# Twenty row sums of a Strassen product moved from VectorE to GpSimd, inside the attention loop

## The chip, the cores and the metric

The kernel runs on one core of one Trainium2 chip. The metric is the device time in microseconds of one execution, the median of several runs. A core has five engines with queues of their own, each strictly in order: TensorE (PE, matmuls and transposes), VectorE (DVE), ScalarE (ACT), GpSimd (POOL) and SyncE (SP, here for DMA issues alone). They wait for each other by semaphores only.

## What is computed

One layer of a hybrid backbone on 512 latent and 128 context tokens of width 1024, all in fp32: a mixer (gated short convolution beside latent attention with 8 heads), then a mixture of 32 experts. The part that matters here is the mixer:

```python
proj = h @ lw['w_in']                       # conv gates and values, q and kv, two merge gates
u = cg * u_in
y_conv = (bg * conv(u)) @ lw['w_conv_out']
s = (einsum(q_nope, k_nope) + einsum(q_rope, k_rope)) * ATTN_SCALE
p = softmax(s)
y_mla = (p @ v) @ lw['w_o']
merged = sigmoid(g_conv) * y_conv + sigmoid(g_mla) * y_mla
x = x + gate1 * (merged @ lw['w_mix_out'])
```

## The kernel before, in words

Each fp32 product is made of three passes over a rounded upper part (hi) and a rest (lo) of both operands: hi·hi, hi·lo, lo·hi (L1503 to L1507). The four large column groups of `w_in` for the convolution (gates `CG`, `BG`, `GC` and values `UU`) are computed by a Strassen scheme of 7 products for each 2x2 block of quarters, 16 such blocks. The moving operands are the quarters of `h` (`A11`, `A12`, `A21`, `A22`, each 128 partitions x 4 x 320) and three sums of them; a fourth sum replaces `A21`. Each sum `d0` to `d3` (tiles `d_sum`, in the trace `d_lo_raw` and `d_last`) is built up from two-operand adds and subtracts, hi and lo parts apart: 10 steps (`SUMS`), each in two halves of 128x640 elements, 20 instructions. They write into memory that held the queries and keys of early heads, so they may not start before the scores of those heads are computed (`s_sc`).

They are made during the attention, which is a loop over 40 units (8 heads x 4 latent blocks of 128 queries and one context block). What the engines do for unit n:

- PE: `scores(n + 2)`, then half of a chunk of the merge gate `g_mla` (`gm_chunk`, 12 matmuls, in 32 of the units), `pv` of the head before where a head begins, then `p_turn(n)`: the transposes of the normalised probabilities, after `s_pn` from DVE.
- ACT: `exps(n + 1)`, then `gm_out` where a gate chunk is complete (copies PSUM to `gms`, two buffers), then the copy of the transposed probabilities to `pT`, then pieces of the hi parts (`quarter_hi`, `unit_hi`, `sum_hi`).
- DVE: after `exps(n)` the reciprocal and the normalisation of `prob` (L2436, L2437), then `top(n + 2)` (the row maximum from PSUM, L2384, which `exps(n + 2)` needs), then one of the 20 sum instructions (`row_sum`, L2429) at the units that `row_turn` lists (5, 10, 12, 13, 15 to 24, 27 to 32), then the lo parts.
- POOL: for each of the 16 gate chunks a DMA that stores `gms` to DRAM (`GMD`, L1478). At chunk 10 it adds weight quarters of the first product (`w_sum(0, 0)`, L1470), at chunks 14 and 15 three more.

The order is written out by hand. The links to the stretch behind: `sum_hi(0)` to `sum_hi(2)` run on ACT at units 35 to 37 and wait for `pchain`, the count of finished sum instructions; `unit_hi(1)` at unit 32 waits for `w_sum(0, 0)`; `gm_out(g)` waits until the store of chunk g - 2 has landed (`gm_w`). The chunks 8, 9 and 10 are complete in units 22, 24 and 27.

Of the kernel before, what the change touches and what calls it, by code (L numbers as in the profile page):

```python
# [19 lines left out]
F32 = mybir.dt.float32  # L20
# [10 lines left out]
NT = T // P  # L31
# [115 lines left out]
def build(nc, io):  # L147
# [114 lines left out]
    d_hi, d_lo, d_sum = [], [], []  # L262
# [10 lines left out]
    for d in range(2):  # L273
# [121 lines left out]
    s_sc, s_mx, s_ex, s_pn, s_tp, s_pe, s_pv, s_oh, s_ol = (sem(n) for n in (  # L395
        "scores", "neg_max", "exps", "probs", "pT_ps", "pT_sb", "pv", "o_hi", "o_lo"))
    s_dhi, s_dlo, pchain = sem("row_sums_hi"), sem("row_sums_lo"), sem("pool_chain")
# [99 lines left out]
    UAHEAD = 6  # L497
    unit_turn = {31 + g: g for g in range(4)}
    sum_turn = {35: 0, 36: 1, 37: 2}
    row_turn = {n: m for m, n in enumerate((5, 10, 12, 13, 15, 16, 17, 18, 19, 20, 21, 22, 23, 24, 27, 28, 29, 30, 31, 32))}  # L500
    ROWS_IN, ROWS_OUT = (0, 6, 10, 16), (8, 18, 16, 20)
    Q_B11, Q_B21, Q_SUM, Q_B22 = (slice(512 * q, 512 * (q + 1)) for q in range(4))
    UNIT_SRC = (Q_B11, Q_SUM, Q_B21, Q_B22, Q_SUM, Q_B22, Q_SUM)
    UNIT_SUM = (None, 0, None, None, 1, 2, 3)
# [27 lines left out]
    A11, A12, A21, A22 = quarter(0, 0), quarter(0, 1), quarter(1, 0), quarter(1, 1)  # L532
# [913 lines left out]
    @block.gpsimd  # L1446
    def _(pool):
        pool.memset(cond[:, :, :], 0.0).then_inc(s_zero, 1)
        pool.wait_ge(s_latn, NT)
        pool.dma_start(io["new_ckv"][0, 0], lat[:, NT - 1, QL:QL + KVL]).then_inc(s_latw, 16)  # L1450
        pool.dma_start(io["new_krope"][0, 0], lat[:, NT - 1, QL + KVL:LAT]).then_inc(s_latw, 16)
        def mod_store(b):
            pool.wait_ge(s_mod, b + 1)
            pool.dma_start(MODW[b - 2], mod[b % 2][:, :]).then_inc(mod_w[b % 2], 16)

        def w_sum(kind, i):

            if kind == 0:
                pool.wait_ge(raw_in[i % 3], conv_in_count(i))
            else:  # L1460
                pool.wait_ge(s_ulo, 7 * i + (None, 2, 4, 5)[kind])
            if kind == 2:
                pool.wait_ge(*sum_done(1, i))
            if kind == 3:
                pool.wait_ge(*sum_done(2, i))
            total, first, other = (raw[i % 3][:, q] for q in (Q_SUM, Q_B11, (Q_B11, Q_B22, Q_B22, Q_B21)[kind]))
            if kind == 2:
                x = pool.tensor_sub(other, total, first)
            else:
                x = pool.tensor_add(total, total, other)  # L1470
            x.then_inc(sum_done(kind, i)[0], 1)

        mod_store(2)
        mod_store(3)
        for g in range(N_CHUNK):
            j, cs = gm_block(g)
            pool.wait_ge(gm_copied, g + 1)
            pool.dma_start(GMD[:, j, cs], gms[g % 2][:, :]).then_inc(gm_w[g % 2], 16)  # L1478
            if g in (3, 7):
                mod_store(4 + g // 4)  # L1480
            if g == 10:
                w_sum(0, 0)
            if g == 14:
                w_sum(0, 1)
                w_sum(1, 0)
            if g == 15:
                w_sum(2, 0)
        w_sum(3, 0)
        for i in range(1, NPROD):
            if i + 1 < NPROD:  # L1490
                w_sum(0, i + 1)
            for kind in range(1, 4):
                w_sum(kind, i)

        for k in range(POOL_LO):
            pool.wait_ge(s_sig, MERGED_HI + k + 1)
            pool.tensor_sub(hT(1, k), merged[k][:, :], hT(0, k).bitcast(F32)).then_inc(s_mlo, 1)
        pool_moe(pool)
# [442 lines left out]
    def _(act):  # L1941
# [38 lines left out]
        for i in range(NT):  # L1980
# [7 lines left out]
            for r, n in ((RQ, QL), (RKV, KVL)):  # L1988
                x = act.activation(stat[:, r + i:r + i + 1], stat[:, r + i:r + i + 1], ACT.Sqrt, scale=1.0 / n,
                                   bias=stat[:, 95:96])  # L1990
# [18 lines left out]
        for i in range(NT):  # L2009
            act.wait_ge(s_tq, i + 1)  # L2010
            for b in range(2):
                x = act.copy(qT[:, 4 * b:4 * b + 4, i * P:(i + 1) * P], v3(bank[turn_bank[b]], 4, P)[0:QK])
            x.then_inc(s_tqe, 1)
        j = 0
        for hp in range(NH // 2):
            for c in range(2):
                act.wait_ge(s_q, KV_PS + j + 1)
                for e in range(2):
                    x = act.copy(kT[0:NOPE, 2 * hp + e, c * 384:(c + 1) * 384],
                                 bank[kv_bank[j % 4]][e * 64:e * 64 + 64, 0:384])  # L2020
# [60 lines left out]

        def sum_hi(d):

            act.wait_ge(pchain, ROWS_OUT[d])
            if d < 3:
                act.wait_ge(s_sc, NT * (5 + d))
                act.copy(d_hi[d][:, :, :], d_sum[d][:, :, :]).then_inc(s_dhi, 1)
            else:
                act.wait_ge(piece_used, N_G)
                act.copy(A21[0], d_sum[3][:, :, :]).then_inc(s_dhi, 1)  # L2090
# [48 lines left out]
        for g in range(UNITS):  # L2139
            i, m = divmod(g, 7)  # L2140
            it, x, j, j4 = product_of(i)
# [42 lines left out]
    def _(dve):  # L2184
# [126 lines left out]
        for i in range(NT):  # L2311
# [8 lines left out]
            if i < NTS:  # L2320
                x = rope(halfview(lat[:, i:i + 1, QL + KVL:LAT], 1),
                         halfview(b[:, QL + KVL:LAT].unsqueeze(1), 1), i, 1)
# [12 lines left out]
        for i in range(NT):  # L2335
# [3 lines left out]
            for c in range(2):  # L2339
                src = v3(bank[q_bank[i % 2][c]], 4, QK)  # L2340
                dst = qtok[i % 2][:, 4 * c:4 * c + 4, :]
# [62 lines left out]
        def sum_lo(d):  # L2404
# [4 lines left out]
            else:  # L2409
                x = dve.tensor_sub(A21[1], d_sum[3][:, :, :], A21[0].bitcast(F32))  # L2410
            x.then_inc(s_dlo, 1)

        d0, d1, d2, d3 = (t[:, :, :] for t in d_sum)
        a11, a12, a21, a22 = ([t.bitcast(F32) for t in q] for q in (A11, A12, A21, A22))
        SUMS = ((d0, a21[0], a22[0], 1), (d0, d0, a21[1], 0), (d0, d0, a22[1], 1),
                (d1, a11[0], d0, 1), (d1, d1, a11[1], 0),
                (d2, a21[0], a11[0], 1), (d2, d2, a21[1], 0), (d2, d2, a11[1], 1),
                (d3, a12[0], d1, 1), (d3, d3, a12[1], 0))

        def row_sum(m):  # L2420

            (dst, x, y, less), h = SUMS[m // 2], m % 2
            ks = slice(2 * h, 2 * h + 2)
            if m in ROWS_IN:
                dve.wait_ge(s_sc, NT * (ROWS_IN.index(m) + 1))
            if m >= 2:
                dve.wait_ge(pchain, m - 1)
            op = dve.tensor_sub if less else dve.tensor_add
            op(dst[:, ks, :], x[:, ks, :], y[:, ks, :]).then_inc(pchain, 1)  # L2429

        top(0)
        top(1)
        for n, (h, i) in enumerate(units):
            b, w = n % 2, KEYS if i < NTS else P
            dve.wait_ge(s_ex, n + 1)
            link(dve.reciprocal(stat[:, 48 + b:49 + b], stat[:, 21 + 4 * b:22 + 4 * b]))  # L2436
            dve.tensor_scalar(prob[b][:, 0:w], prob[b][:, 0:w], stat[:, 48 + b:49 + b], None,  # L2437
                              ALU.mult).then_inc(s_pn, 1)
            if n + 2 < len(units):
                top(n + 2)  # L2440
            if n in row_turn:
                row_sum(row_turn[n])
            if h >= 1 and i == 1:
                o_lo(h - 1)
            if n in ada_turn:
                late_mod(n)
            if n - 1 in split_turn:
                quarter_lo(*split_turn[n - 1])
            if n - 1 in unit_turn:
                unit_lo(unit_turn[n - 1])  # L2450
            if n - 1 in sum_turn:
                sum_lo(sum_turn[n - 1])
# [260 lines left out]
```

## Time and profile before

| | |
|---|---|
| median of 3 runs | 897.1 us (896.67 to 898.5) |
| the profiled execution | 897.1 us, of which the span of its instructions is 895.3 us |
| PE busy | 848.5 us (95%) |
| DVE, ACT, POOL busy | 533.9 us, 323.5 us, 202.3 us |
| attention loop | about 99 us to 245 us after the span's start |

How to read the rows further down: a timeline row has the start and the duration in us, the engine, the line, the operation with output<-inputs, and in square brackets how long the engine idled before it and who ended that. Instructions of one line that follow each other are merged, with their number behind an x; the duration is then that of the whole group. A row by stretch has the window, its length, then the busy us of PE, of PE's weight loads, of DVE, ACT and POOL with the number of instructions, then the clock granted to TensorE as a share of full speed, the DMA share and GB/s. A row by line has busy us, the mean ns of one, and the idle time before. A span on POOL is rough, and a busy PE is not PE at its peak.

### The profile page before, as it was taken

What the parts mean: (1) busy time and instruction counts of PE and PEld (TensorE: products, weight loads), DVE (VectorE), ACT (ScalarE), POOL (GpSimd) and SP (SyncE); (2) the same over time, 40 slices, a digit from 0 to 9 for tenths busy, and PEclk for the clock granted to TensorE, in tenths of its full rate; (3) what the DMA queues carried; (4) which work ended last, traced back from release to release, by engine and by line L of the source; (5) the groups of instructions that cost most, each with busy time, mean ns of one, the idle gap of its engine ahead of it and who ended that gap; (6) DMA issues with size and microseconds to landing.
All of it is one profiled execution on the core that took longest, in us unless ns stands there. A gap on an engine that the chain in (4) does not pass through costs nothing. (4 is left out here: it accounts for less than half of the span.)

```text
span 895.3 us, 15156 instructions
## 1 busy us (share of the span) xinstructions
PE 848.5 (95%) x5886; PEld 667.3 (75%) x5886; DVE 533.9 (60%) x1096; ACT 323.5 (36%) x652; POOL 202.3 (23%) x187
## 2 busy tenths in 40 slices
PE   5999999999899999999999999994999999999996
PEld 4787687888799999999999998872555555555551
DVE  3668265777779888896951494288343434343433
ACT  5256654565643435334532232242111111111123
POOL 0000000101243535354100040212223333333320
PEclk9999999999999999999999999995999999999999
DMA  8973633720031333323350257879999999999948
GB/s 331 352 285 129 222 135 117 208 70 23 23 96 48 96 95 95 77 65 94 118 210 27 95 145 245 225 289 372 371 415 415 415 415 413 416 414 415 415 155 349
DMA packets 90592, 199.04 MB, mean 222 GB/s; under 512 B 11897, under 2 KB 60009, under 8 KB 77977
## 3 DMA queue, kind: packets, MB, share of 16 engines
q1 hardware_dynamic: 82696, 181.72, 56.6%
q0 software_dynamic: 7824, 16.36, 4.9%
q8 instruction: 47, 0.77, 0.4%
q14 instruction: 25, 0.20, 0.1%
HBM read 189.30 MB, written 18.17 MB: 232 GB/s over the span
## 5 line engine op out<-in xcount | busy, mean ns | idle before, releaser
L936 PE MATMUL pair<-w_ug,xgT 128*64 128x256 f32 x1184 | 137.5, 385 | 1.3 <-ACT xgT L1073 1.3
L1505 PE MATMUL pair<-hT,hi 128*128 128x320 f32 x384 | 125.5, 327 | 4.8 <-ACT p_s L2146 4.8
L1506 PE MATMUL pair<-hT,hi 128*128 128x320 f32 x384 | 118.7, 309 | 0.0
L1507 PE MATMUL pair<-hT,lo 128*128 128x320 f32 x384 | 118.7, 309 | 0.0
L936 PEld LDWEIGHTS pair<-w_ug,xgT 128*64 128x64 f32 x1184 | 84.3, 138 | 41.7 <-issue 3.9
L2402 DVE TENSOR_TENSOR lo<-raw,hi 128x512 fp32r<-128x512 f32 x112 | 99.0, 907 | 12.6 <-ACT hi L2080 12.2
L2080 ACT CAST hi<-raw 128x512 fp32r<-128x512 f32 x112 | 68.1, 622 | 85.9 <-POOL raw L1470 56.5
L1470 POOL TENSOR_TENSOR raw<-raw 128x512 f32<-128x512 f32 x48 | 69.9, 1470 | 98.8 <-DVE lo L2402 97.9
L1079 ACT ACTIVATE sa<-pair 64x256 f32<-64x256 f32 x37 | 14.1, 380 | 193.7 <-PE pair L936 193.7
L1505 PEld LDWEIGHTS pair<-hT,hi 128*128 128x128 f32 x384 | 72.1, 188 | 7.8 <-issue 5.5
L1506 PEld LDWEIGHTS pair<-hT,hi 128*128 128x128 f32 x384 | 72.2, 188 | 1.8
L955 PE MATMUL pair<-w_dn,actT 128*64 128x512 f32 x296 | 71.7, 605 | 1.3 <-issue 0.9
L1507 PEld LDWEIGHTS pair<-hT,lo 128*128 128x128 f32 x384 | 72.1, 188 | 0.0
L2195 DVE TENSOR_TENSOR lo<-raw,hi 128x2048 fp32r<-128x2048 f32 (+2 forms) x15 | 31.3, 2084 | 51.6 <-ACT hi L1956 51.4
L1505 PE MATMUL pair<-d_hi,hi 128*128 128x320 f32 x192 | 59.4, 310 | 0.0
L1507 PE MATMUL pair<-d_hi,lo 128*128 128x320 f32 x192 | 59.3, 309 | 0.0
L1506 PE MATMUL pair<-d_lo,hi 128*128 128x320 f32 x192 | 59.3, 309 | 0.0
L766 POOL DMA_INDIRECT expert_rows<-yo,lists x33 | 33.2, 1006 | 113.1 <-DVE yo L1273 113.1
L1259 DVE TENSOR_TENSOR act_v<-pair,sa 64x256 f32<-64x256 f32 x37 | 15.4, 417 | 70.3 <-ACT sa L1079 63.2
L1956 ACT CAST hi<-raw 128x2048 fp32r<-128x2048 f32 (+3 forms) x16 | 25.2, 1572 | 82.5 <-PE pair L1516 60.3
L2384 DVE TENSOR_REDUCE stat<-pair 128x1 f32<-128x640 f32 x32 | 26.4, 824 | 45.0 <-PE pair L1697 44.9
L1277 DVE COPY actT<-pair 128x128 f32<-128x128 f32 x37 | 10.8, 292 | 68.6 <-PE pair L943 68.6
(385 smaller groups left out, 1714.2 us busy)
## 6 DMA issues: line engine op xcount, KB each, us to landing
w_ug<-in_w_up SPq DMA_DIRECT2D x32, 1024.0 KB
w_ug<-in_w_gate SPq DMA_DIRECT2D x32, 1024.0 KB
w_dn<-in_w_down SPq DMA_DIRECT2D x32, 1024.0 KB, 22.5
ada_a<-in_w_ada SPq DMA_DIRECT2D x14, 1024.0 KB, 11.9
raw<-in_w_ada SPq DMA_DIRECT2D x10, 1024.0 KB, 5.9
raw<-in_w_in SPq DMA_DIRECT2D x16, 512.0 KB, 4.0
raw<-in_w_in SPq DMA_DIRECT2D x32, 256.0 KB, 4.7
ya<-expert_rows SPq DMA_DIRECT2D x5, 1024.0 KB, 9.4
```

What stands on the lines that cost most here:

```text
L766: pool.indirect_dma_start(out=y_half, out_offset=bass.IndirectOffsetOnAxis(ap=at, axis=0), in_=yo[p][:, :], in_offset=None, bounds_check=4 ...
L936: x = pe.matmul(bank[2 + d % 2][g * SL:(g + 1) * SL, 0:DE], xgT[d % 2][:, k, h * SL:(h + 1) * SL], w_ug[r][:, g, h, k, :], start=(n == 0), ...
L955: x = pe.matmul(bank[5 + d % 2][c * SL:(c + 1) * SL, :], actT[d % 2][:, f, :], w_dn[r][:, f, c * HD:(c + 1) * HD], start=(f == 0), stop=(f ...
L1470: x = pool.tensor_add(total, total, other)
L1505: pe.matmul(out, st[0], mv[0], start=first, stop=False, skip_group_check=adds)
L1506: pe.matmul(out, st[0], mv[1], start=False, stop=False, skip_group_check=adds)
L1507: return pe.matmul(out, st[1], mv[0], start=False, stop=last, skip_group_check=adds)
L1956: act.copy(hi[n % 2][:, 0:size], raw_at(n)[:, 0:size]).then_inc(hi_done, 1)
L2080: act.copy(unit_w(g)[0], unit_src(g)).then_inc(s_uhi, 1)
L2195: dve.tensor_sub(lo[n % 2][:, 0:size], raw_at(n)[:, 0:size], hi[n % 2][:, 0:size].bitcast(F32)).then_inc(lo_done, 1)
L2384: link(dve.tensor_reduce(stat[:, 46 + b:47 + b], both(b), mybir.AxisListType.XY, ALU.max))
L2402: dve.tensor_sub(w_lo, unit_src(g), w_hi.bitcast(F32)).then_inc(s_ulo, 1)
```

## The change

The 20 sum instructions leave VectorE's queue and go to GpSimd's. Their operands and their order among themselves stay. They no longer stand one by one in the units of the attention, but in three blocks in the loop over the gate chunks: 8 behind the store of chunk 8, 8 behind the store of chunk 9, 4 behind the store of chunk 10, there ahead of `w_sum(0, 0)`. The first block waits for the scores of 20 units, which covers the heads 0 to 3; each instruction waits for the one before the last (`pchain`). `sum_hi` on ScalarE now waits for all 20 in each case, where it waited for those of its own sum.

```diff
-    row_turn = {n: m for m, n in enumerate((5, 10, 12, 13, 15, 16, 17, 18, 19, 20, 21, 22, 23, 24, 27, 28, 29, 30, 31, 32))}
-    ROWS_IN, ROWS_OUT = (0, 6, 10, 16), (8, 18, 16, 20)
...
+        def row_sum(n):
+
+            dst, x, y, less = SUMS[n]
+            for h in range(2):
+                ks = slice(2 * h, 2 * h + 2)
+                if n:
+                    pool.wait_ge(pchain, 2 * n - 1 + h)
+                op = pool.tensor_sub if less else pool.tensor_add
+                op(dst[:, ks, :], x[:, ks, :], y[:, ks, :]).then_inc(pchain, 1)
+
...
             pool.dma_start(GMD[:, j, cs], gms[g % 2][:, :]).then_inc(gm_w[g % 2], 16)
             if g in (3, 7):
                 mod_store(4 + g // 4)
+            if g == 8:
+                pool.wait_ge(s_sc, 4 * NT)
+            for n in range(max(4 * (g - 8), 0), min(4 * (g - 7), len(SUMS))):
+                row_sum(n)
             if g == 10:
                 w_sum(0, 0)
...
-            act.wait_ge(pchain, ROWS_OUT[d])
+            act.wait_ge(pchain, 20)
...
-        def row_sum(m):
-
-            (dst, x, y, less), h = SUMS[m // 2], m % 2
-            ks = slice(2 * h, 2 * h + 2)
-            if m in ROWS_IN:
-                dve.wait_ge(s_sc, NT * (ROWS_IN.index(m) + 1))
-            if m >= 2:
-                dve.wait_ge(pchain, m - 1)
-            op = dve.tensor_sub if less else dve.tensor_add
-            op(dst[:, ks, :], x[:, ks, :], y[:, ks, :]).then_inc(pchain, 1)
...
-            if n in row_turn:
-                row_sum(row_turn[n])
```

POOL's queue around the gate chunks 8 to 13, before (`gate_rows<-gms` is a store, `raw<-raw` a weight sum, ISA the setting up of GpSimd's library):

```order
L1478 DMA gate_rows<-gms 128x320 x3
L1470 ISA
L1470 TENSOR_TENSOR raw<-raw 128x512
L1478 DMA gate_rows<-gms 128x320 x4
L1470 TENSOR_TENSOR raw<-raw 128x512 x2
```

The same place in the changed kernel:

```order
L1493 DMA gate_rows<-gms 128x320
L1469 ISA
L1469 TENSOR_TENSOR d_lo_raw<-hT_0,hT_1 128x640 x2
L1469 TENSOR_TENSOR d_lo_raw<-d_lo_raw,hT_0 128x640 x2
L1469 TENSOR_TENSOR d_lo_raw<-d_lo_raw,hT_1 128x640 x2
L1469 TENSOR_TENSOR d_lo_raw<-hT_0,d_lo_raw 128x640 x2
L1493 DMA gate_rows<-gms 128x320
L1469 TENSOR_TENSOR d_lo_raw<-d_lo_raw,hT_0 128x640 x2
L1469 TENSOR_TENSOR d_lo_raw<-hT_0 128x640 x2
L1469 TENSOR_TENSOR d_lo_raw<-d_lo_raw,hT_0 128x640 x4
L1493 DMA gate_rows<-gms 128x320
L1469 TENSOR_TENSOR d_last<-hT_1,d_lo_raw 128x640 x2
```

Between two stores there now stand eight sum instructions, and the stores of chunks 9, 10 and 11 stand behind them.

DVE's queue at the units 23 and 24, before (RECIPROCAL and the TENSOR_SCALAR on `prob` normalise, TENSOR_REDUCE is the row maximum):

```order
L2429 TENSOR_TENSOR d_lo_raw<-d_lo_raw,hT_0 128x640
L2436 RECIPROCAL stat<-stat 128x1
L2437 TENSOR_SCALAR prob<-prob,stat 128x128
L2384 TENSOR_REDUCE stat<-pair 128x1
L2387 TENSOR_SCALAR stat<-stat 128x1
L2429 TENSOR_TENSOR d_lo_raw<-d_lo_raw,hT_0 128x640
L2436 RECIPROCAL stat<-stat 128x1
L2437 TENSOR_SCALAR prob<-prob,stat 128x640
```

The same place in the changed kernel:

```order
L2437 RECIPROCAL stat<-stat 128x1
L2438 TENSOR_SCALAR prob<-prob,stat 128x128
L2403 TENSOR_REDUCE stat<-pair 128x1
L2406 TENSOR_SCALAR stat<-stat 128x1
L2437 RECIPROCAL stat<-stat 128x1
L2438 TENSOR_SCALAR prob<-prob,stat 128x640
```

The sums are gone from between a maximum and the next normalisation; nothing else moved on DVE.

## Rows read from the trace of the kernel before

**Rows 1.** Busy time by stretch, attention: units 22 to 35, then the last four.

```profile
180.00:232.00 52.00, 52.00 (x344) 44.56 (x343) 38.53 (x88) 29.75 (x70) 4.71 (x7) 1.00 0.11 38
232.00:245.00 13.00, 10.03 (x69) 8.80 (x69) 11.44 (x16) 8.88 (x18) 4.90 (x5) 1.00 0.07 25
```

**Rows 2.** Who waited for whom, 180 to 232 us: total, times, longest.

```profile
POOL gate_rows L1478 <- ACT gms L2058: 41.4, 6, 9.2
DVE stat L2384 <- PE pair L1697: 14.9, 9, 3.7
```

**Rows 3.** The row sums on DVE, by source line (two of six groups, 20 instructions).

```profile
L2429 DVE TENSOR_TENSOR d_lo_raw<-d_lo_raw,hT x10: 814/816/816, 148.5 to 205.0; 128x640 f32<-128x640 f32 x10
...
L2429 DVE TENSOR_TENSOR d_last<-d_last,hT x2: 814/814/815, 216.2 to 219.3; 128x640 f32<-128x640 f32 x2
```

**Rows 4.** POOL's adds by source line: ns min/median/max.

```profile
L1497 POOL TENSOR_TENSOR hT<-merged,hT x5: 1576/2557/3059, 514.0 to 528.9; 128x640 fp32r<-128x640 f32 x5
...
L1470 POOL TENSOR_TENSOR raw<-raw x48: 1259/1305/2279, 202.6 to 437.3; 128x512 f32<-128x512 f32 x48
```

**Rows 5.** Timeline of POOL, stores of chunks 8, 9, 10 and the first sums.

```profile
185.36 0.63 POOL L1478 DMA_DIRECT2D gate_rows<-gms  x1 [7.39 <-ACT gms L2058]
192.14 0.54 POOL L1478 DMA_DIRECT2D gate_rows<-gms  x1 [6.14 <-ACT gms L2058]
201.91 0.54 POOL L1478 DMA_DIRECT2D gate_rows<-gms  x1 [9.23 <-ACT gms L2058]
202.55 1.30 POOL L1470 TENSOR_TENSOR raw<-raw 128x512 f32<-128x512 f32 x1
...
235.42 2.51 POOL L1470 TENSOR_TENSOR raw<-raw 128x512 f32<-128x512 f32 x2
```

**Rows 6.** Timeline of DVE: normalisations of the units 24, 25, 28 and 37.

```profile
188.12 0.29 DVE L2437 TENSOR_SCALAR prob<-prob,stat 128x128 f32<-128x128 f32 x1
...
191.51 0.56 DVE L2437 TENSOR_SCALAR prob<-prob,stat 128x640 f32<-128x640 f32 x1
...
202.06 2.15 DVE L2437 TENSOR_SCALAR prob<-prob,stat 128x640 f32<-128x640 f32 x1
...
235.38 2.92 DVE L2437 TENSOR_SCALAR prob<-prob,stat 128x640 f32<-128x640 f32 x1
```

**Rows 7.** Timeline of PE: transposes of the units 24, 25, 29 and 37.

```profile
191.22 0.27 PE L1714 MATMUL pair<-cst,prob 128*128 128x128 f32 x1
...
195.02 0.77 PE L1714 MATMUL pair<-cst,prob 128*128 128x128 f32 x5
...
207.78 0.27 PE L1714 MATMUL pair<-cst,prob 128*128 128x128 f32 x1
...
238.36 0.77 PE L1714 MATMUL pair<-cst,prob 128*128 128x128 f32 x5 [1.70 <-DVE prob L2437]
```

**Rows 8.** Timelines of POOL and of DVE around 514 us, two-input adds on both.

```profile
513.95 4.10 POOL L1497 TENSOR_TENSOR hT<-merged,hT 128x640 fp32r<-128x640 f32 x2 [75.36 <-ACT hT L2174]
...
506.24 1.22 DVE L2195 TENSOR_TENSOR lo<-raw,hi 128x1024 fp32r<-128x1024 f32 x1 [11.26 <-ACT hi L1956]
...
514.01 2.60 DVE L2195 TENSOR_TENSOR lo<-raw,hi 128x1024 fp32r<-128x1024 f32 x1
```

**Rows 9.** Timeline of ACT: exponentials of unit 24, then `unit_hi(1)` and `gm_out(13)`.

```profile
185.78 0.37 ACT L2041 ACTIVATE prob<-pair,stat 128x128 f32<-128x128 f32 x1
...
220.67 0.63 ACT L2080 CAST hi<-raw 128x512 fp32r<-128x512 f32 x1
...
222.92 0.42 ACT L2058 COPY gms<-pair 128x320 f32<-128x320 f32 x1 [1.27 <-PE pair L1507]
```

**Rows 10.** Landing of the gate stores, tile `gms`.

```profile
DMA to landing us min/median/max: 2.1/2.1/5.2
```

**Rows 11.** Busy time by stretch around the router, where PE idled.

```profile
604.00:611.00 7.00, 0.55 (x8) 0.41 (x9) 5.90 (x23) 1.80 (x5) 1.53 (x3) 0.50 0.99 403
...
623.00:627.00 4.00, 3.83 (x22) 2.50 (x24) 3.02 (x8) 0.02 (x1) 1.57 (x1) 0.57 0.99 405
```

**Rows 12.** Busy time by stretch, last third: weights of the experts stream.

```profile
650.00:700.00 50.00, 50.00 (x365) 27.41 (x366) 20.48 (x42) 7.66 (x16) 15.23 (x15) 1.00 1.02 415
```

More of the change, by code:

```diff
@@ L1454, in mod_store @@
             pool.dma_start(MODW[b - 2], mod[b % 2][:, :]).then_inc(mod_w[b % 2], 16)
+        d0, d1, d2, d3 = (t[:, :, :] for t in d_sum)
+        a11, a12, a21, a22 = ([t.bitcast(F32) for t in q] for q in (A11, A12, A21, A22))
+        SUMS = ((d0, a21[0], a22[0], 1), (d0, d0, a21[1], 0), (d0, d0, a22[1], 1),
+                (d1, a11[0], d0, 1), (d1, d1, a11[1], 0),
+                (d2, a21[0], a11[0], 1), (d2, d2, a21[1], 0), (d2, d2, a11[1], 1),
+                (d3, a12[0], d1, 1), (d3, d3, a12[1], 0))
+        def row_sum(n):
[6 more added lines that the diff above has]
+                op(dst[:, ks, :], x[:, ks, :], y[:, ks, :]).then_inc(pchain, 1)
         def w_sum(kind, i):
@@ L2411, in sum_lo @@
             x.then_inc(s_dlo, 1)
[L2413 to L2418, printed above, removed]
-        def row_sum(m):
-            (dst, x, y, less), h = SUMS[m // 2], m % 2
-            ks = slice(2 * h, 2 * h + 2)
-            if m in ROWS_IN:
-                dve.wait_ge(s_sc, NT * (ROWS_IN.index(m) + 1))
-            if m >= 2:
-                dve.wait_ge(pchain, m - 1)
-            op = dve.tensor_sub if less else dve.tensor_add
-            op(dst[:, ks, :], x[:, ks, :], y[:, ks, :]).then_inc(pchain, 1)
         top(0)
```

## The prediction

> **What bounds the kernel now.** I read the busy time by stretch first, then who waits for whom inside the attention, then the timelines of POOL, DVE and PE side by side. In the stretch that the change touches PE is busy 52.00 of 52.00 us at full clock, DVE 38.53 and POOL 4.71 [rows 1]. The waits say the same: DVE idled 14.9 us for PE's scores, POOL 41.4 us for the gate chunks that it stores [rows 2]. So the attention is bound by PE, and time that DVE gains is worth nothing there. What PE needs in each unit is the normalised `prob`; from the end of DVE's normalisation to PE's transposes there is 191.22 - 188.41 = 2.8 us in unit 24 and 195.02 - 192.07 = 3.0 us in unit 25 [rows 6, 7]. That is the slack that a late DVE has. Only in the last four units does PE lose time, 13.00 - 10.03 = 3.0 us [rows 1], and 1.70 us of it stands ahead of the transposes of unit 37, which waited for a normalisation that took 2.92 us [rows 7]. What PE loses in the attention is not given back: PE is full up to the router, and the stage of the experts, which begins after it, runs at 415 GB/s of weights with all 16 DMA engines busy [rows 12], each load released by a matmul. A delay here goes through to the end.
>
> **What leaves DVE.** 20 instructions of 0.815 us [rows 3] = 16.3 us. None of them stands ahead of a wait of PE: they run in units in which PE never idles. Worth 0 on the path. The upper bound of a gain is the 3.0 us that PE loses in the last four units, and the row sums have no part in these (the last one starts at 219.3). I take 0.
>
> **What comes to POOL.** 20 adds of 128x640. The nearest row is POOL's own add of 128x640 with two inputs, 1.576 us at its shortest [rows 4]; its median of 2.557 contains waits. Two adds in a row of 1.30 each took 2.51 together [rows 5], so a successor starts some 0.04 early: 8 adds are 8 x 1.576 - 7 x 0.04 = 12.3 us, 4 adds 6.2 us. The sums read two blocks of 320 elements in a row, which no row of POOL shows; if that costs a fifth more, a block of 8 is 14.8 us. Set alone, 33 us in 41.4 us of idle POOL is free. What decides is what POOL's adds do to DVE.
>
> **The port between POOL and DVE.** The normalisation of 128x640 takes 0.56 us alone [rows 6]. That of unit 28 began at 202.06 and took 2.15: POOL's add ran from 202.55 to 203.85, and it ended at 204.21. That of unit 37 began at 235.38 and took 2.92: POOL ran two adds without a gap from 235.42 to 237.93, and it ended at 238.30 [rows 5, 6]. Both end 0.36 us after POOL's last add, so all the moving of data came after it; in the second case DVE stood through both adds and was passed over at the boundary between them. In the first it had begun 0.49 us ahead of the add, behind a DMA issue, and still lost. Two-input adds of DVE behave otherwise: at 514.01 one that takes 1.22 alone took 2.60, began beside the first of two POOL adds and ended at 516.61, while the pair took 4.10 instead of 3.1 [rows 8]. That one got in between. So a normalisation waits for a whole run of adds by the one row that shows a boundary, and for one add at most if it behaves as the two-input adds do. I take the first, because it is the same instruction in the same loop.
>
> What the page states speaks against it. The Trainium skill, SBUF — State Buffer, section Who interferes with whom, says the shared pair of ports goes to whoever issues first, for the whole instruction, and the other blocks until that one finishes; by it the wait is one add. The trace agrees for the two-input adds (2.60 against 1.22 us) and not for unit 37 (2.92 us, two adds). By the rule the sum would be that of the first rival below.
>
> **The sum.** Block 1: the store of chunk 8 is issued from 185.36 to 185.99 [rows 5], adds 186.0 to 198.3. The exponentials of unit 24 end at 186.15 [rows 9], so its normalisation cannot start earlier and stands until 198.3, plus 0.2 for 128 columns. PE comes to its transposes at 191.22 [rows 7]: a stall of 198.5 - 191.2 = 7.3 us. Meanwhile chunk 9 is complete and its store waits on POOL. Block 2: store 198.3 to 198.9, adds to 211.2. DVE gets the port for unit 24 and does the maximum of unit 26 (0.8 us); its normalisation of unit 25 comes at some 199.7 and stands until 211.2, done at 211.6. PE has 195.02 - 191.22 = 3.8 us of work between the transposes of units 24 and 25 [rows 7] and is there at 198.5 + 3.8 = 202.3: a stall of 9.3 us. Block 3, counted from the issue of the store of chunk 10: 0.6 for the store, 6.2 for four adds, 1.3 for `w_sum(0, 0)` = 8.1 us. Unit 28 is normalised just ahead of it, since DVE is 0.8 us earlier; unit 29 stands until 8.1 + 0.4 = 8.5. PE is at its transposes 207.78 - 201.91 = 5.9 us after the store: a stall of 2.6 us. Together 7.3 + 9.3 + 2.6 = 19.2 us.
>
> The granted clock can fall in such stalls. Around the router it stood at 0.50 (1.2 GHz) in the 7 us where PE was busy for 0.55, and in the stretch after PE had work again it was 0.57 over 4.00 us [rows 11]: 4.00 x 0.43 = 1.7 us lost until 2.4 GHz were back. Behind block 1 such a loss lies under the stall of block 2; behind block 2 it counts once: 1.7 us. Bounds are 0 (no fall: a pause of 1.70 us at 237 left it at 1.00) and 3.4 (a second one behind block 3). I take 1.7.
>
> The rest costs nothing on this branch. POOL finishes `w_sum(0, 0)` while PE stalls, so `unit_hi(1)` and the stores of chunks 11 and later find it done. `sum_hi` at unit 35 asks for all 20 sums, which are complete by unit 29. The waits on `pchain` reach two instructions back and are fulfilled when the next could start.
>
> Span 895.3 + 19.2 + 1.7 = 916.2 us. The profiled execution took 897.1, which is its span plus 1.8 and also the median of the three runs, so the time is 918.0 us. With adds that cost a fifth more it is 2.5 + 2.5 + 1.2 = 6.2 higher, 924; with 3.4 for the clock 926. Without the fall, and with one of the stalls shorter by a unit's 3 us, it is 913. **Own range 913 to 926, chance 0.62.**
>
> **First rival: the port changes hands at every add.** For it speaks the row at 514 us, against it unit 37. Each normalisation then waits up to 1.58 us, which the 2.8 us of slack cover in most units; units 27 and 29 come near, for some 1 us together. But POOL becomes late: its 20 adds, 3 stores and one weight sum are 30.8 + 1.8 + 1.3 = 33.9 us, and each block of 8 also lets in some four DVE instructions at 0.4 to 0.6, two blocks and a half together 4 to 5 us. From 185.4 this ends at 223.3 to 224.3, where `unit_hi(1)` wants the weight sum at 220.67. The store of chunk 11 is issued behind it and lands 0.6 + 2.1 later [rows 10], at 226 to 227, where `gm_out(13)` wants its buffer at 222.92 [rows 9], ahead of the copy that PE's next transposes need. Late by 3 to 4 us, less what is left of the slack, plus 1: +3 to +5 us, 900 to 902. Chance 0.25.
>
> **Second rival: not slower.** The same mechanism, if DVE takes less than 1.4 us from POOL: then POOL ends its work at 185.4 + 33.9 = 219.3, ahead of 220.67, the store lands at 222.0, ahead of 222.92, and all lies in PE's shadow. The point from which it decides is a delay of 1.4 us in POOL's 34 us. Time 897.1, within 0.2% (1.8 us, about what a measurement of this kernel tells from no change). Against it: DVE has at least 8 instructions with a claim on the port in that stretch. Chance 0.08.
>
> **Third: faster.** That DVE, relieved, makes up part of the 3.0 us in the last units. Nothing in the rows leads there, since those units hold the same instructions as before. 895; chance 0.02. The last 0.03 are for more than 926.
>
> **How the numbers follow.** The likeliest case gives 918.0. It and the first rival hold 0.87; the range reaches from the one to the other, 900 to 926. Faster 0.02, same 0.08, slower 0.90.
>
> **What would show it.** Right: normalisations of some 12 us in unit 24 and in unit 25, and one of 6 to 8 us behind the store of chunk 10; three gaps of PE ahead of transposes, of 7, 9 and 3 us; a granted clock under 1.00 somewhere from 190 to 215; from unit 36 on the old picture, shifted. Wrong: normalisations of at most 2.2 us each with adds of POOL at 2.0 and more (the port changes hands), and a wait of ACT for POOL at `unit_hi(1)` in place of PE's gaps; or adds of 128x640 at 1.9 us, which would lengthen each stall in proportion.

## The result and the profile after

Changed kernel: 925.3 us, median of 4 runs (924.8 to 926.0), beside 897.1 us for the kernel before on the same chip: ratio 1.0312, 95% interval 1.0294 to 1.0331. The profiled execution took 926.75 us with a span of 924.9, 29.6 us more than before; the prediction had 918.0 and a span of 916.2. That execution is 1.4 us above the median, so a little of the 29.6 is scatter.

The busy time by stretch (window, length, then PE, PE's weight loads, DVE, ACT, POOL, clock, DMA share, GB/s). The first row answers [rows 1], the second and third lie around PE's stop in it:

```profile
180.00:232.00 52.00, 30.93 (x183) 25.63 (x181) 43.64 (x40) 16.96 (x40) 32.81 (x24) 0.80 0.06 21
...
191.00:196.00 5.00, 0.27 (x2) 0.01 (x1) 5.00 (x1) 0.43 (x1) 5.00 (x4) 1.00 0.00 0
196.00:216.00 20.00, 5.44 (x19) 3.00 (x21) 18.22 (x10) 1.57 (x4) 14.40 (x11) 0.50 0.02 8
```

PE, busy for 52.00 of 52.00 us before, is busy for 30.93. DVE shows 43.64 us with 40 instructions where it had 38.53 with 88: most of that is not work but two instructions that stand, for 23.23 and 6.62 us. Who waited for whom in the same stretch (total, times, longest), for [rows 2]:

```profile
POOL gate_rows L1493 <- ACT gms L2077: 21.3, 2, 13.8
PEld pair L1733 <- DVE prob L2438: 19.6, 1, 19.6
...
PE pair L1733 <- DVE prob L2438: 19.3, 1, 19.3
```

A new wait has taken the first place among PE's: one of 19.3 us for the normalised `prob`. The timeline of POOL (L1493 is the store of a gate chunk, L1469 the sums, L1485 the weight sum), for [rows 5]:

```profile
185.25 0.54 POOL L1493 DMA_DIRECT2D gate_rows<-gms  x1 [7.51 <-ACT gms L2077]
185.90 3.08 POOL L1469 TENSOR_TENSOR d_lo_raw<-hT,hT 128x640 f32<-128x640 f32 x2
188.93 6.04 POOL L1469 TENSOR_TENSOR d_lo_raw<-d_lo_raw,hT 128x640 f32<-128x640 f32 x4
194.94 3.01 POOL L1469 TENSOR_TENSOR d_lo_raw<-hT,d_lo_raw 128x640 f32<-128x640 f32 x2
197.90 0.56 POOL L1493 DMA_DIRECT2D gate_rows<-gms  x1
198.48 3.02 POOL L1469 TENSOR_TENSOR d_lo_raw<-d_lo_raw,hT 128x640 f32<-128x640 f32 x2
...
204.43 5.99 POOL L1469 TENSOR_TENSOR d_lo_raw<-d_lo_raw,hT 128x640 f32<-128x640 f32 x4
224.20 0.56 POOL L1493 DMA_DIRECT2D gate_rows<-gms  x1 [13.78 <-ACT gms L2077]
224.78 3.08 POOL L1469 TENSOR_TENSOR d_last<-hT,d_lo_raw 128x640 f32<-128x640 f32 x2
227.82 3.07 POOL L1469 TENSOR_TENSOR d_last<-d_last,hT 128x640 f32<-128x640 f32 x2
230.85 1.25 POOL L1485 TENSOR_TENSOR raw<-raw 128x512 f32<-128x512 f32 x1
```

DVE beside it, for [rows 6]; L2382 makes a lo part and is an instruction with two inputs:

```profile
187.28 23.23 DVE L2438 TENSOR_SCALAR prob<-prob,stat 128x128 f32<-128x128 f32 x1
...
211.53 0.55 DVE L2438 TENSOR_SCALAR prob<-prob,stat 128x640 f32<-128x640 f32 x1
...
226.04 6.62 DVE L2382 TENSOR_TENSOR lo<-raw,hi 128x512 fp32r<-128x512 f32 x1
...
232.76 0.29 DVE L2438 TENSOR_SCALAR prob<-prob,stat 128x128 f32<-128x128 f32 x1
```

And PE's transposes of units 24 and 25, for [rows 7]:

```profile
210.56 0.48 PE L1733 MATMUL pair<-cst,prob 128*128 128x128 f32 x1 [19.29 <-DVE prob L2438]
217.31 0.77 PE L1733 MATMUL pair<-cst,prob 128*128 128x128 f32 x5
```

Read together: the normalisation of unit 24, an instruction of 0.29 us, began at 187.28 behind POOL's first add and ended at 210.51, after all sixteen adds of the blocks 1 and 2 and after the store between them at 197.90. PE stood from 191.27 to 210.56. Block 3 is a second, smaller case: here the instruction beside the adds is a two-input one, it stood for 6.62 us, through four adds and the weight sum, and unit 29 came late by 2.89 us for PE. The adds took 1.52 us each, no more than single ones do (1.55 to 1.59, in the run with single sums below), so POOL lost nothing.

Where the 29.6 us are, by the starts of PE's transposes: 19.45 at unit 24 (210.56 against 191.22, and the changed kernel had been 0.11 us ahead until unit 23), 2.95 between units 24 and 25 (217.31 - 210.56 = 6.75 us for work that took 3.80), 3.05 at unit 29, 1.65 behind it at unit 30, together 27.1. The last matmul ahead of the router starts at 624.68 against 597.68, so these arrive whole; about 2.6 us more come at the router and behind it.

### The profile page after: what moved, and what is told of

It is laid out like the page before. It is cut to its first block and busy times, and to the rows that moved or that the text cites. A ratio compares the mean times of both kernels' runs of the same rounds, so it can differ in the third digit from the quotient of the medians.

```text
span 924.9 us, 15153 instructions
## 1 busy us (share of the span) xinstructions
PE 854.8 (92%) x5886; PEld 669.8 (72%) x5886; DVE 548.2 (59%) x1076; ACT 323.8 (35%) x652; POOL 232.1 (25%) x207
## 5 line engine op out<-in xcount | busy, mean ns | idle before, releaser
L1485 POOL TENSOR_TENSOR raw<-raw 128x512 f32<-128x512 f32 x48 | 69.5, 1461 | 98.6 <-DVE lo L2421 98.4
L748 POOL DMA_INDIRECT xg<-h_rows,lists x37 | 38.4, 1039 | 57.6 <-PE pair L922 33.1
```

Of the source, the lines that this page charges most:

```text
L748: pool.indirect_dma_start(out=xg[p][:, :], out_offset=None, in_=h2_half, in_offset=bass.IndirectOffsetOnAxis(ap=at, axis=0), bounds_check= ...
```

## The experiments

Times are compared with runs of the kernel before on the same chip, taken in between (medians 898.5, 898.0 and 898.7 us in the three groups).

**A gap between the adds.** If a run of ready adds (adds whose waits are fulfilled before their turn comes) keeps DVE out, an add that has to wait for the one directly before it should let DVE in. In the changed kernel:

```diff
-                if n:
-                    pool.wait_ge(pchain, 2 * n - 1 + h)
+                if n or h:
+                    pool.wait_ge(pchain, 2 * n + h)
```

> The blocks stand where the change put them, but each add waits for the one directly before it, so the next cannot be handed to POOL while one runs; in the kernel before, such a strictly chained pair left 0.6 us between the adds (257.35 after 256.56). Theory A (a run of adds without a gap keeps the port): the gap lets DVE in, no normalisation takes over 2.3 us, the stalls of 19.3 and 2.9 us vanish and the clock stays up; POOL needs 20 x 2.15 = 43 us and becomes late for ScalarE's unit at 220, so 900 to 908 us. Theory B (POOL comes before DVE as long as adds are queued, gap or not): the long normalisation stays, even longer, 925 to 935 us. Theory C (not the port: the stores and sums come late): no better than the changed kernel, 925 or more.

900.35 us, ratio 1.0017 (1.0007 to 1.0027), span 898.0. DVE's timeline, the longest normalisation beside the sums:

```profile
200.62 1.80 DVE L2438 TENSOR_SCALAR prob<-prob,stat 128x640 f32<-128x640 f32 x1
```

PE's timeline, the transposes behind it, with the one gap of some size among the sums:

```profile
202.48 0.77 PE L1733 MATMUL pair<-cst,prob 128*128 128x128 f32 x5 [1.08 <-DVE prob L2438]
```

The same 20 instructions at the same places now cost 2 us instead of 28. So the cost is in how they follow each other, not in their work, and the stand of DVE is its cause. The gap is much smaller than I expected. The 0.6 us that I had read between two adds of the kernel before contained a wait for DVE; here the third add starts at 189.54, 0.07 us behind the end of the second at 189.47, where it overlapped it by 0.05 us in the changed kernel. What the first rival expected of each normalisation (up to 1.6 us) is what happens once there are gaps.

**The blocks ahead of their store.** Each block moves ahead of the DMA issue of its chunk:

```diff
             pool.wait_ge(gm_copied, g + 1)
+            if g == 8:
+                pool.wait_ge(s_sc, 4 * NT)
+            for n in range(max(4 * (g - 8), 0), min(4 * (g - 7), len(SUMS))):
+                row_sum(n)
             pool.dma_start(GMD[:, j, cs], gms[g % 2][:, :]).then_inc(gm_w[g % 2], 16)
```

> Each block stands ahead of the store of its chunk instead of behind it. The first block then starts from an idle POOL with no DMA issue ahead of it, the second still comes behind the store of chunk 8. Theory D (the port is kept only by a run that follows a DMA issue, as in all starved cases so far, 202, 235 and 187 us, while the pairs that let DVE in at 514 and 287 us had none): in the first block a normalisation waits for one add, at most 2.2 us, and the long one begins with the second block, some 12 us; 908 to 918 us. Theory A (any run of ready adds): the first block starves DVE as before, one normalisation of 20 us or more; 922 to 930 us.

920.89 us, ratio 1.0243 (1.0216 to 1.0271). The time is above what I expected, but the timelines say more than it does. POOL's:

```profile
185.08 3.07 POOL L1469 TENSOR_TENSOR d_lo_raw<-hT,hT 128x640 f32<-128x640 f32 x2 [7.30 <-ACT gms L2077]
188.11 6.33 POOL L1469 TENSOR_TENSOR d_lo_raw<-d_lo_raw,hT 128x640 f32<-128x640 f32 x4
194.40 3.77 POOL L1469 TENSOR_TENSOR d_lo_raw<-hT,d_lo_raw 128x640 f32<-128x640 f32 x2
198.11 0.56 POOL L1497 DMA_DIRECT2D gate_rows<-gms  x1
198.70 3.08 POOL L1469 TENSOR_TENSOR d_lo_raw<-d_lo_raw,hT 128x640 f32<-128x640 f32 x2
```

DVE's, the last normalisation beside the first block and what follows:

```profile
195.09 1.65 DVE L2438 TENSOR_SCALAR prob<-prob,stat 128x640 f32<-128x640 f32 x1
198.82 19.31 DVE L2382 TENSOR_TENSOR lo<-raw,hi 128x512 fp32r<-128x512 f32 x1
```

The first block is a run of eight ready adds with no store ahead of it, and DVE's instructions beside it took at most 1.65 us: they get in between the adds, at POOL's expense (the last two adds took 3.77 us instead of 3.01). The second block is the same run, but it follows the store at 198.11 directly, and now DVE stood for 19.31 us, through that block, the next store and the third. It ended at 218.13, ahead of the end of the weight sum that follows one more store (217.73 to 219.24), so this last issue did not keep it out; why not, no run shows. In this one kernel, which sums they are aside, the two blocks differ in the DMA issue ahead, and in that the first starts from an idle POOL. The next run parts these two. **The reading to be tested: a run of ready adds holds DVE off only when it hangs on a DMA issue of POOL.** My range of 908 to 918 us had missed that the second and third block would again be one stand.

**The store from another queue.** That makes a direct test: the blocks stay as in the changed kernel, only the issue of the gate stores goes from POOL to ScalarE.

```diff
-            pool.dma_start(GMD[:, j, cs], gms[g % 2][:, :]).then_inc(gm_w[g % 2], 16)
...
             act.copy(gms[g % 2][:, :], bank[7][:, 0:HALF]).then_inc(gm_copied, 1)
+            j, cs = gm_block(g)
+            act.wait_ge(gm_copied, g + 1)
+            act.dma_start(GMD[:, j, cs], gms[g % 2][:, :]).then_inc(gm_w[g % 2], 16)
```

> ScalarE issues the stores of the gate chunks right behind its copy; POOL has the three blocks of adds as in the changed kernel, and no DMA issue near them. Theory D: blocks start from an idle POOL, DVE is let in after each add, 898 to 902 us. Theory A: one long normalisation of 12 us in each of two blocks, 910 us or more.

898.51 us, ratio 1.0009 (0.9999 to 1.0019). Blocks 1 and 2 are now sixteen ready adds without anything between, and the longest normalisation is 1.68 us. The second block, which follows the first without idle time, lets DVE in as well, so it is the issue that counts and not an idle POOL. The same kernel also explains the row on which the prediction rested, unit 37, where the kernel before has a store at 234.87 directly ahead of two weight sums [rows 5, 6]. The two weight sums in POOL's timeline:

```profile
236.75 3.08 POOL L1485 TENSOR_TENSOR raw<-raw 128x512 f32<-128x512 f32 x2 [16.52 <-ACT gms L2076]
```

And unit 37's normalisation in DVE's:

```profile
237.29 1.41 DVE L2440 TENSOR_SCALAR prob<-prob,stat 128x640 f32<-128x640 f32 x1
```

Without the store the same two sums take 3.08 us instead of 2.51 and the normalisation 1.41 instead of 2.92: DVE got in between.

**One gap behind the store, or the whole landing.** How much distance from the issue is needed? First, only the second add of each block waits for the first; then, the block waits until its store has landed:

```diff
+                if h and n % 4 == 0:
+                    pool.wait_ge(pchain, 2 * n + 1)
```

> As the changed kernel, but the second add of each block waits for the first, so there is one gap behind each store and then a run without gaps. Theory D (the port is kept by a run that hangs on a DMA issue, not by ready adds as such; the first block of e2_ahead, started from an idle POOL, let DVE in): the one gap is enough, DVE waits for one add each time, 899 to 903 us. Theory A (any run of ready adds keeps it): DVE stands through the 7 adds behind the gap, some 10 us in each of the first two blocks, 908 to 920 us.

```diff
+            if g in (8, 9, 10):
+                pool.wait_ge(gm_w[g % 2], 16 * (g // 2 + 1))
```

> As the changed kernel, but each block waits until the store of its own chunk has landed, some 2.1 us; then the 8 adds run without a gap. Theory D: an idle POOL between the DMA issue and the first add is enough, no DVE instruction takes over 2.3 us, 899 to 904 us (the later stores come 2 x 2 us later). Theory A: 920 us or more, the run is as long as before.

With one gap: 899.45 us, ratio 1.0016 (1.0006 to 1.0026), no normalisation beside the sums over 1.83 us:

```profile
190.59 1.83 DVE L2440 TENSOR_SCALAR prob<-prob,stat 128x640 f32<-128x640 f32 x1
```

So three added waits do it, and behind each gap the adds are ready ones again. With the landing: 903.79 us, ratio 1.0063 (1.0045 to 1.0082). There too no normalisation is over 1.76 us, but POOL starts each block 1.6 to 1.7 us later and loses time to DVE in each, so that it becomes the late one. The waits from 215 to 232 us (total, times, longest):

```profile
ACT hi L2101 <- POOL raw L1485: 4.5, 1, 4.5
...
PE pair L1718 <- ACT prob L2062: 2.8, 1, 2.8
```

`unit_hi(1)` on ScalarE waited 4.5 us for the weight sum, and PE 2.8 us for ScalarE. That is the chain of the prediction's first rival, made to happen.

**The sums on POOL, one by one.** Each half sum goes back to its old unit and waits for that unit's normalisation, but stays on POOL (the stores are tied to their units in the same loop):

```diff
+        for n in range(len(units)):
+            if n in gm_turn and gm_turn[n][1]:
+                store(gm_turn[n][0])
+            if n in row_turn:
+                pool.wait_ge(s_pn, n + 1)
+                row_sum(row_turn[n])
```

> All 20 sums on POOL, but one at a time in the units in which DVE had them, each started when the normalisation of its unit has ended. Theory A and the first rival alike: one add of 1.55 us ends before the next normalisation some 3.4 us later, PE never waits for it; what POOL does costs nothing and what DVE is relieved of brings nothing: 896 to 898 us. If instead work on POOL as such or the relief of DVE counts, the time moves by more than 2 us from 897.

899.09 us, ratio 1.0003 (0.9991 to 1.0016). The busy time from 180 to 232 us:

```profile
180.00:232.00 52.00, 52.00 (x343) 44.33 (x342) 39.46 (x78) 29.71 (x71) 19.61 (x17) 1.00 0.12 37
```

PE is full again. The 16.3 us that DVE is relieved of are worth nothing and POOL's adds cost nothing by themselves, within the 0.16% of the interval. Where a short run hangs on a store, the stand is there too, only short: from 203.81 a two-input instruction of DVE took 3.62 us beside two adds behind the store of chunk 10 and its weight sum.

**No sums at all.** To see the worth of both together, the sums are left out, with four memsets on DVE in their place:

```diff
-            for n in range(max(4 * (g - 8), 0), min(4 * (g - 7), len(SUMS))):
-                row_sum(n)
...
+            if n in (5, 16, 21, 27):
+                d = (5, 16, 21, 27).index(n)
+                dve.wait_ge(s_sc, NT * (d + 1))
+                dve.memset(d_sum[d][:, :, :], 0.0).then_inc(pchain, 1)
```

> The 20 sums are left out on both engines; four memsets on DVE fill their place, so the convolution branch is computed from wrong rows. Theory A: the attention is bound by PE and the sums on DVE cost nothing, so 896 to 898 us, equal to the kernel before. If the relief of DVE had a value, this is its whole: under 896 us.

912.57 us, ratio 1.0152, far outside the 896 to 898 that I expected. Other values now reach the router, so the experts may get other rows; that this is the cause, no row here shows. Up to the router the two kernels run alike (PE busy 51.88 of 52 us from 180 to 232; the transposes of unit 39 at 244.18 against 243.99), the difference lies behind 800 us. So the total says nothing about the sums. The attention part agrees with the run above: taking the sums out gains nothing there.

**A single block, long and short.** The prediction's first term was a block of eight by itself, which the changed kernel does not show. The kernel before, all its sums on DVE, gets eight, and in a second kernel four, extra subtracts behind the store of chunk 8 (DVE's first write of the same memory, at unit 29, waits for them):

```diff
+            if g == 8:
+                pool.wait_ge(s_sc, 4 * NT)
+                for m in range(8):
+                    if m >= 2:
+                        pool.wait_ge(s_zero, m)
+                    ks = slice(2 * (m % 2), 2 * (m % 2) + 2)
+                    pool.tensor_sub(d_sum[3][:, ks, :], A21[0].bitcast(F32)[:, ks, :], A22[0].bitcast(F32)[:, ks, :]).then_inc(s_zero, 1)
```

> The kernel before, with its row sums on VectorE, plus eight extra subtracts of 128x640 on GpSimd behind the store of chunk 8, each waiting for the one before the last. Their output is written over later and changes nothing. A single block, with no store and no second block behind it. Theory now held (a run of adds directly behind a DMA issue keeps the port for its whole length): the adds run from some 185.9 to 198.1, VectorE's instruction that begins beside them stands to 198.1, and PE has one gap of 198.5 - 191.2 = 7.3 us; the clock falls some 5 us into the gap as in the changed kernel and stays low for some 6 us after PE has work again, which loses 3 us. Time 897.5 + 7.3 + 3.0 = 908, within 906.5 to 909.5. With the prediction's price of the clock (1.7 us) it is 906.5; without a fall of the clock 905. Rival (the run in the changed kernel was held together by the store between its two blocks, or by what the sums read and write): VectorE comes in earlier and the time is under 902.

> The same with four extra subtracts instead of eight. Theory now held: the adds run from 185.9 to 192.0, VectorE stands to 192.0, and PE, which comes to its transposes at 191.2, has a gap of 192.3 - 191.2 = 1.1 us, too short for the clock to fall. Time 897.5 + 1.1 = 898.6, within 897.8 to 899.4. So four adds cost 1.1 us and eight cost 10: the 2.8 us of slack hide the first two or three. Rival (the cost grows with the number of adds from the first one on): half of what eight cost, 902 to 903.

Eight: 909.05 us, ratio 1.0115 (1.0097 to 1.0132). DVE's timeline, in which the sum of unit 23 (L2438) is the instruction that stands:

```profile
186.13 0.82 DVE L2391 TENSOR_REDUCE stat<-pair 128x1 f32<-128x640 f32 x1 [0.39 <-PE pair L1704]
186.99 0.15 DVE L2394 TENSOR_SCALAR stat<-stat 128x1 f32<-128x1 f32 x1
187.06 11.66 DVE L2438 TENSOR_TENSOR d_lo_raw<-d_lo_raw,hT 128x640 f32<-128x640 f32 x1
```

PE's timeline, the transposes of units 24 and 25:

```profile
199.17 0.47 PE L1721 MATMUL pair<-cst,prob 128*128 128x128 f32 x1 [7.93 <-DVE prob L2446]
205.95 0.77 PE L1721 MATMUL pair<-cst,prob 128*128 128x128 f32 x5
```

And the busy time by stretch, with the clock in the third column from the end:

```profile
196.00:205.00 9.00, 5.83 (x21) 3.25 (x23) 7.53 (x13) 1.57 (x4) 2.54 (x3) 0.50 0.05 18
```

Four: 901.28 us, ratio 1.0031 (1.0019 to 1.0043). The same instruction in DVE's timeline:

```profile
187.04 5.70 DVE L2438 TENSOR_TENSOR d_lo_raw<-d_lo_raw,hT 128x640 f32<-128x640 f32 x1
```

PE's transposes of unit 24:

```profile
193.19 0.33 PE L1721 MATMUL pair<-cst,prob 128*128 128x128 f32 x1 [1.97 <-DVE prob L2446]
```

So a lone block behind a store holds DVE off for its own length, with nothing behind it needed. Eight adds make a gap of 7.93 us and 2.98 us at the low clock behind it (6.78 us from unit 24 to 25 instead of 3.80). Four make 1.97 us and none. My 1.1 us for the four was too low: DVE's standing sum ends 0.69 us behind POOL's last add (192.74 against 192.05), and the reciprocal and the normalisation take 0.4 more. The time lies above the 897.8 to 899.4 that I expected, but by the ratio (up to 1.0043) also clear of half of what eight cost, which would be 1.0058. Twice the adds cost nearly four times as much by the ratios (0.0115 against 0.0031): the slack swallows the first 4 - 1.97 / 1.52 = 2.7 adds, and of these two stops only the long one made the clock fall. The rival, that the store between the blocks or the sums' own operands held the run together, is out.

**The one loss that was there before.** The last thing the theory points at is the kernel before: its 1.70 us at unit 37 come from two weight sums behind a store in a unit without slack. They are moved to chunks whose units have some:

```diff
-            if g == 14:
+            if g == 11:
                 w_sum(0, 1)
+            if g == 13:
                 w_sum(1, 0)
-            if g == 15:
                 w_sum(2, 0)
```

> The kernel before (row sums on DVE) with three weight sums of POOL elsewhere: the one for product 1 behind the store of chunk 11, the next two of product 0 behind chunk 13, where they stood behind chunks 14 and 15. There the normalisations have slack; at unit 37 one stood 2.92 us behind a DMA issue and two adds, and PE waited 1.70 us, at unit 39 another 0.66 us. If the port is what PE waited for: these two waits go, 894.5 to 896 us, ratio 0.997 to 0.999. If the ScalarE and DVE work on the sums' hi and lo parts is next in line there, within 0.1% of before.

894.71 us against 898.01, ratio 0.9961 (0.9947 to 0.9974): faster than both kernels. The busy time of the last units, for the second row of [rows 1]:

```profile
232.00:245.00 13.00, 12.39 (x91) 10.95 (x91) 10.18 (x18) 10.79 (x20) 1.11 (x2) 1.00 0.07 26
```

The normalisation of unit 37 in DVE's timeline:

```profile
235.30 0.55 DVE L2437 TENSOR_SCALAR prob<-prob,stat 128x640 f32<-128x640 f32 x1
```

PE is busy for 12.39 of the 13 us instead of 10.03, and the normalisation takes 0.55 us instead of 2.92. These 2.36 us are the 1.70 ahead of unit 37 and 0.66 ahead of unit 39; what the last 0.9 us of the 3.3 are, no row here shows.

**Both remedies.** Last, that kernel with the gate stores on ScalarE as well (the two diffs above together).

> The kernel before with the weight sums moved to the chunks 11 and 13 and with the gate chunks stored from ScalarE's queue, so that no DMA issue stands directly ahead of a weight sum on GpSimd. With the sums moved alone it was 894.7 us, and the normalisation of unit 28 still stood for 2.1 us behind GpSimd's first weight sum, with 0.18 us left ahead of PE. Theory now held: that one becomes shorter, but PE did not wait for it, and the 16 issues of 0.05 to 0.1 us each on ScalarE lie in its idle time; the time stays within 0.2% of 894.7, 893 to 896.5. Rival (standing aside still costs something that the gaps do not show): 892.5 or less. Rival (ScalarE is delayed where its copies release PE): 897 or more.

896.27 us, ratio 0.9973 (0.9963 to 0.9984), so no further gain. Unit 28's normalisation went from 2.15 to 1.41 us, where PE did not wait for it. It lies 1.6 us above the kernel with the weight sums moved alone, or 0.12% by the ratios, whose intervals overlap; whether ScalarE's issues cost anything is open.

## Why the prediction was right, and where it was off

The direction and the place were right: slower by 3.1%, by DVE standing beside runs of adds in the attention, with PE waiting for it. The time lies in the range, 7.3 us above the forecast and 0.7 us under its upper end. That it does is in part luck: one step failed, two terms were mis-sized or left out, all of them on the low side, and two more were right for a wrong reason. The upper end allowed for slower adds, which did not come, and for a second fall of the clock, which did. By its steps:

- **PE bounds the attention, DVE's relief is worth 0.** Right: with the sums on POOL and the stand taken away the time is that of before within 0.2% (the runs with single sums, with one gap, with the stores on ScalarE).
- **20 adds of 1.576 us, no price for two blocks of 320.** 1.52 us each for the most part; eight took 12.05 us where I had 12.3. Right.
- **DVE stands through a run of adds.** True of this kernel, but the reason was wrong. I read unit 37 against the pair at 514 us [rows 6, 8] and put the difference down to the kind of DVE instruction: normalisations stand, two-input adds get in. The runs show that the kind does not matter. Two-input ones stood for 11.66, 19.31 and 6.62 us, and normalisations got in at 1.4 to 1.8. What differed between the two rows was on POOL: a store directly ahead at 234.87, and 75.36 us of idle time ahead at 513.95, which stands in the row's own brackets.
- **Block 1, a stall of 7.3 us.** The lone block gave 7.93. The term was sound.
- **DVE gets the port at the store between the blocks, block 2 stalls for 9.3.** This step failed. DVE did not get in beside the store, and one stand of 23.23 us took the place of two. PE's stop is then 19.29 us instead of 7.3 + 9.3 = 16.6: the maximum and the 3.8 us of work that I let PE do between the two did not take place in between. That is 3.8 more, less 1.0 by which the adds and the normalisation behind them were done earlier than summed: 2.7 us of the miss.
- **Block 3, 2.6 us.** 2.89, by the two-input instruction ahead of the normalisation, not by the normalisation. Right in size only.
- **The clock, 1.7 us, at most 3.4.** Mis-sized. The clock stood at 0.50 from 196 to 216 us, some 6 us past the end of the stop, which cost 2.95 us at unit 25, and it fell again behind block 3 (0.58 from 233 to 237) at 1.65: 4.6 us. I had taken the price from the last 4 us of a low stretch [rows 11] and left out its part ahead of 623 us, in which PE already had work in pieces. The lone block gave 2.98 for one fall.
- **What is lost in the attention goes through to the end.** Yes, all 27.0 us, and 2.6 more that I had at nothing. Around the router the low clock lasts longer. The stretch at the low level in the kernel before:

```profile
603.00:626.00 23.00, 9.75 (x93) 6.43 (x91) 18.73 (x81) 6.09 (x14) 5.21 (x6) 0.50 1.00 367
```

And in the changed kernel:

```profile
630.00:657.00 27.00, 12.78 (x107) 8.32 (x105) 18.93 (x82) 6.08 (x14) 5.62 (x6) 0.50 0.91 337
```

PE was busy for 3.03 us more in the second window. About 0.5 of them are work that lies behind the end of the first window and was still at the low level there (the clock was 0.77 from 626 to 627), so some 2.5 us more ran at half the clock, an estimate of 1.2 us lost. The low stretch lasted 27.3 us here and in the run with the blocks ahead of their store, and from the last matmul ahead of the router to the end these two took 300.2 and 300.0 us. In the kernel before and in the other runs, the one without sums aside, it lasted 20.5 to 23.9 us and that part took 296.6 to 298.6. Why it lasts longer in these two no run shows. The remaining 1.4 us are assigned to nothing here; the profiled execution is as much above the median.

The sum of the misses: 2.7 for the joined stands, 0.3 at block 3, 2.9 for the clock in the attention, 2.6 around the router, together 8.5 of the 8.7 us between the spans.

The Trainium skill (SBUF — State Buffer, section Who interferes with whom) has the second engine wait until the first one's instruction finishes. The trace agrees where no DMA issue stands directly ahead of POOL's run (1.83 us at most) and not where one does: 23.23 us for an instruction of 0.29. The same section says that a DVE instruction with two SBUF inputs contends with a GpSimd one that reads SBUF, and that a reduction does not. Here the trace agrees on both: DVE's two-input sum at 187.06 stood for 11.66 us, and the maximum at 186.13, which reads PSUM, took its usual 0.82 beside the first of POOL's subtracts.

## What to carry to other kernels

In this kernel, GpSimd arithmetic beside a busy VectorE is cheap as long as it does not follow a DMA issue of GpSimd's own without a gap, and as long as nothing waits for GpSimd (being late by 1.6 us a block cost 0.6%). Where it must stand behind one, let the second instruction wait for the first, or issue the DMA from another queue: three waits were worth 26 us here. When two rows of a trace seem to contradict each other, look at what stood ahead of each on both engines before putting it down to the kind of the instruction. And look through the kernel that is there for the same pattern at a place without slack, since moving three instructions there gave 0.4%, where moving twenty off a busy engine gave nothing at best.

## What the runs showed of the hardware

- With a DMA issue of GpSimd directly ahead, 4 to 16 ready adds behind it kept DVE's instruction standing until the last had ended (5.70, 11.66, 19.31 and 23.23 us), through the DMA issues at 197.90 (changed kernel) and 210.64 (blocks ahead of their store), but not through the one at 217.16 in the latter. With 1.7 us between issue and adds, with one add that waits for the one before it, or without the issue, the longest stand was 1.83 us. The spacing of POOL's adds is the same at first in both cases (two in 3.08 and in 3.07 us), so the spacing does not tell them apart. What the issue leaves behind in GpSimd these runs don't tell.
- Standing is mutual once DVE gets in: POOL's pair of adds then took 3.3 to 3.77 us instead of 3.01.
- In the long stop the clock granted to PE was 1.00 from 191 to 196 us and 0.50 (1.2 of 2.4 GHz) from 196 to 216, where PE had work again from 210.56. Beside the stop of 1.97 us it stayed at 1.00; the stop of 7.93 us cost 2.98 us more behind its end. A stop of 2.89 us was enough too: behind the one at block 3 the clock was 0.58 from 233 to 237 us, which cost 1.65 us.
